# Storing the ring's weights in memory in the order in which the requests read them

## The diff under test

The weights that pass through the ring (`win`, `wout`, `gu2`, `dn2`) are stored differently in device memory. Before, row p of a tile held the data of partition p, so a request read every fourth row: 32 pieces of 8 KB that begin 32 KB apart. Now the 32 rows of request 0 are stored first, then those of request 1, 2 and 3, so that a request reads 256 KB in one piece. The partitions that it writes, its size, the number of requests, their order and all waits are as before. The host lays the data out once, outside the measured time.

```diff
@@ load_ring(r)
                 for q in range(PARTS):
                     j = PARTS * r + q
                     if j >= UNDER_WAY:
                         request_wait(sp, j - UNDER_WAY)
-                    sp.dma_start(slot_of(r)[q:P:PARTS, :], src[q:P:PARTS, :]).then_inc(ring_in[j % UNDER_WAY], 16)
+                    sp.dma_start(slot_of(r)[q:P:PARTS, :], src[q * P // PARTS:(q + 1) * P // PARTS, :]).then_inc(ring_in[j % UNDER_WAY], 16)
@@ lay_out (on the host)
+    def by_request(w):
+        return w.reshape(-1, P // PARTS, PARTS, UNIT).transpose(0, 2, 1, 3).reshape(-1, P, UNIT)
+
@@
-        "win": win.reshape(10, P, UNIT), "wout": w_o.reshape(4, P, UNIT),
-        "gu2": gate_up(a["ffn2_w_gate"], a["ffn2_w_up"]), "dn2": dn2,
+        "win": by_request(win), "wout": by_request(w_o),
+        "gu2": by_request(gate_up(a["ffn2_w_gate"], a["ffn2_w_up"])), "dn2": by_request(dn2),
```

## The program it belongs to

```python
x = x + 0.5 * swiglu(rmsnorm(x, ffn1_norm), ffn1_w_gate, ffn1_w_up, ffn1_w_down)
h = rmsnorm(x, mix_norm)
z = h @ w_in
gb, gc, xv, q, k, v, qi, ki, wi = jnp.split(z, SPLIT_POINTS, axis=-1)
# ... gated convolution of gc * xv; attention over the keys that the indexer picks ...
x = x + jnp.concatenate([conv_out, attn], axis=-1) @ w_out
x = x + 0.5 * swiglu(rmsnorm(x, ffn2_norm), ffn2_w_gate, ffn2_w_up, ffn2_w_down)
```

## Baseline

| | us |
|---|---|
| median of three runs | 547.16 (544.66, 547.16, 568.18) |
| the profiled execution | 544.34 |
| its span on the slowest core (core 5) | 542.5 |
| spans of the 8 cores | 536.5 to 542.5 |
| TensorE busy | 522.3 (96%) |
| VectorE busy | 381.6 (70%) |
| ScalarE busy | 214.5 (40%) |

### One profiled run, no edit

The page is one execution under the profiler, slowest core; times in us unless marked ns, Lnnn a source line. Parts: engine busy times, 40 slices in busy tenths (PEclk is TensorE's granted clock), DMA queues, the critical chain, the costliest instruction groups (busy, mean ns, idle before and its releaser), DMA issues.

```text
span 542.5 us, 13543 instructions; the slowest of 8 cores (536.5 to 542.5 us)
## 1 busy us (share of the span) xinstructions
PE 522.3 (96%) x5611; PEld 473.0 (87%) x5611; DVE 381.6 (70%) x694; ACT 214.5 (40%) x433; POOL 42.4 (8%) x54
## 2 busy tenths in 40 slices
PE   8999999999999999999999999999998999988887
PEld 7788999999999999999999998878778679888887
DVE  3789997979899797979979797794499833322200
ACT  4854644435454454454544544462141341100000
POOL 0010000000000000000000000053124901000000
PEclk9999999999999999999999999999999999989999
DMA  8631533343422233332323312997599999999875
GB/s 217 215 112 48 157 121 114 117 118 116 104 92 77 80 117 118 117 117 85 88 81 100 117 40 79 284 290 234 157 283 276 283 300 306 296 290 268 271 245 175
DMA packets 21981, 90.94 MB, mean 168 GB/s; under 512 B 5152, under 2 KB 6048, under 8 KB 15904
## 3 DMA queue, kind: packets, MB, share of 16 engines
q1 hardware_dynamic: 21632, 90.00, 55.2%
q10 hardware_dynamic: 288, 0.09, 0.1%
HBM read 89.44 MB, written 0.62 MB: 166 GB/s over the span
## 4 chain that ended last, share of the span: by engine, by line
PE 80%; DVE 9%; DMA 7%; issue 2%; ACT 1%; SPq 1%
PE ps L702 11%; PE ps L704 11%; PE ps L703 11%; PE ps L643 11%; PE ps L644 10%; PE ps L645 10%; PE ps L980 10%; DMA ring<-gu 5%; DMA x<-xt 2%; DVE score L1486 2%; DVE top L1485 2%; PE ps L912 1%; PE ps L746 1%; DVE xl L1254 1%; DVE rp L1474 1%
## 5 line engine op out<-in xcount | busy, mean ns | idle before, releaser
L702 PE MATMUL ps<-xt_h,wh 128*128 128x256 f32 x288 | 81.4, 283 | 0.6 <-ACT snap L1032 0.6
L704 PE MATMUL ps<-xt_h,wl 128*128 128x256 f32 x288 | 81.5, 283 | 0.0
L703 PE MATMUL ps<-xt_l,wh 128*128 128x256 f32 x288 | 81.5, 283 | 0.0
L643 PE MATMUL ps<-hid,wh 128*128 128x512 f32 x176 | 68.9, 392 | 0.0
L644 PE MATMUL ps<-hid,wh 128*128 128x512 f32 x176 | 68.9, 391 | 0.0
L645 PE MATMUL ps<-hid,wl 128*128 128x512 f32 x176 | 68.5, 389 | 0.0
L703 PE MATMUL ps<-xl,wh 128*128 128x256 f32 x216 | 61.1, 283 | 0.0
L704 PE MATMUL ps<-xh,wl 128*128 128x256 f32 x216 | 61.1, 283 | 0.0
L702 PE MATMUL ps<-xh,wh 128*128 128x256 f32 x216 | 61.1, 283 | 0.0
L702 PEld LDWEIGHTS ps<-xt_h,wh 128*128 128x128 f32 x288 | 55.1, 191 | 2.0 <-issue 0.7
L703 PEld LDWEIGHTS ps<-xt_l,wh 128*128 128x128 f32 x288 | 55.1, 191 | 1.3
(11 more groups left out here) (230 smaller groups left out, 968.0 us busy)
## 6 DMA issues: line engine op xcount, KB each, us to landing
raw<-gu SPq DMA_DIRECT2D x44, 512.0 KB, 5.0
ring<-gu SPq DMA_DIRECT2D x72, 256.0 KB, 5.2
raw_dn<-dn SPq DMA_DIRECT2D x22, 512.0 KB, 5.9
ring<-dn SPq DMA_DIRECT2D x36, 256.0 KB, 5.0
ring<-win SPq DMA_DIRECT2D x28, 256.0 KB, 5.3
ring<-wout SPq DMA_DIRECT2D x16, 256.0 KB, 5.7
x<-xt SPq DMA_DIRECT2D x4, 512.0 KB, 11.0
ring_x<-win SPq DMA_DIRECT2D x8, 256.0 KB, 5.2
```

What stands on the lines that cost most here:

```text
L643: pe.matmul(out, ah, bh, start=first, stop=False)
L702: pe.matmul(out, ah, bh, start=fresh, stop=False, skip_group_check=True)
L703: pe.matmul(out, ah, bl, start=False, stop=False, skip_group_check=True)
L704: mm = pe.matmul(out, al, bh, start=False, stop=last, skip_group_check=True)
```

## Measured

Slower: a run takes 0.51% more time than it did.

| | before | changed |
|---|---|---|
| median, same chip | 546.28 us (8 runs) | 548.77 us (8 runs) |
| ratio, with its 95% interval | | 1.0051 (1.0027 to 1.0075) |
| profiled execution | 544.34 us | 549.53 us |
| its span on the slowest core | 542.5 us (core 5) | 547.6 us (core 4) |
| spans of the 8 cores | 536.5 to 542.5 | 539.2 to 547.6 |

What follows compares the result with a forecast made beforehand. Transfers were taken to bound the last 110 us, with TensorE close behind. The sum was 0 us on the ring, less perhaps 1 us for quicker packets: 546 us median, with 542 us (4% shorter packets) to 552 us (6% longer) named.

Steps and rivals of the forecast that it cites:

- the transfers set the pace of the last 110 us: Second feed-forward's weights through the ring: 16 DMA engines 91 to 99% busy until 520 us, moving 273 to 303 GB/s.
- The room for a gain: TensorE's matmuls from the ring: about 19.7 us is all that faster transfers could give back, part of which would stay.
- The 17.3 us of waiting: TensorE's matmuls from the ring: waiting for nothing the profile shows, most of it taken as ring data just come.
- The forecast of 0 to -1 us: On the ring: 0 us, less perhaps 1 us if packets get slightly quicker, giving a median of 546 us.
- no byte, request, packet or wait changes: Ring requests: no transfer, byte, wait or instruction removed; still 32 partitions of 8 KB, 256 KB; only packet time could move.
- the rate seems to belong to the engines and not to the order of the source: DMA engines: about 300 GB/s at full share with 4 KB pieces, 312 and 296 GB/s in the ring's stage with 8 KB.
- The evidence for that step: First feed-forward, 512 KB requests: down weights in one piece land in 5.9 us, gate and up with gaps in 5.0 us.
- the rate at full share: Rate divided by DMA busy share: 105 GB/s at 0.35 gives 300; the ring's 303 / 0.97 gives 312, 293 / 0.99 gives 296.
- The argument that the requests of a tile are under way together: Ring: a tile's four requests run together, six at a time, so both versions read the same 1 to 1.5 MB stretch.
- The named way to the other side: Engines reading neighbouring rows collide in memory: packets 6% longer, some 100 us bound by transfers grow 6 us, to 552 us.

## Review

### Why the prediction was wrong

- That the transfers set the pace of the last 110 us, with TensorE close behind, was right. TensorE's matmuls are as quick as before (median 232 ns), and in the second feed-forward they waited 11.8 us instead of 9.5 us in the mean of eight cores (two executions of the kernel before, one of the changed kernel at full clock).
- The room for a gain was misread. The 17.3 us of waiting adds the idle time of the matmuls to that of the weight loads, which for the most part stand idle at the same time; on that core the matmuls of the second feed-forward alone waited 9.9 us and those of the projections 1.4 us. So faster transfers could have given back some 11 us and not 19.7 us. The forecast of 0 to -1 us does not rest on it.
- That no byte, request, packet or wait changes was right: 21,632 packets and 90.00 MB in both, and the same instructions.
- The step that failed: "the rate seems to belong to the engines and not to the order of the source", and with it a sum of 0 to -1 us. The order does matter, and the sum is +2.5 to +2.7 us. In a kernel of transfers alone, with six requests under way, a request of 32 rows of 8 KB moved 310.6 GB/s with the rows 32 KB apart and 298.7 GB/s with the rows in one piece, 3.8% less.
- The evidence for that step could not bear it. It compared two loads of the first feed-forward that both read 4 KB rows at most 8 KB apart, and so are both of the near kind (pitches up to 12 KB were slow in the transfers alone), in a stage where the DMA engines were busy for a share of 0.35 and TensorE for all of 160 us, so that slower requests would not have shown in the time. Their landing times even pointed the other way: 5.9 us for the load in one piece and 5.0 us for the one with gaps. And it took the rate at full share, which is the size of a packet over its mean time. That number did stay: the mean 8 KB packet took 424 and 412 ns before and 420 and 421 ns in the changed kernel.
- The argument that the requests of a tile are under way together and cover the same stretch in both versions fell as well: pieces taken in a scattered order, far from each other, moved 302.2 GB/s, near the 298.7 of pieces in order. What counts is how near each other the rows of one request are, which the engines read at the same time.
- The named way to the other side (engines that read neighbouring rows collide in the memory) came nearest to what was measured, though a collision itself is not shown, and it had a wrong price: it was priced by a mean packet 6% longer. What grew is the tail. Packets over 1.5 us went from 0.4% to 1.0% of the 8 KB packets of the second feed-forward, and the 16 engines of a request finish 1.73 us apart instead of 1.58 us.

**The main cause of the measured outcome.** A request that reads its 32 rows in one piece is served more slowly than one that reads them 32 KB apart, and the second feed-forward waits for these requests. When the rows of a request lie close together, the 16 engines get them more unevenly. A request is done when its slowest engine is, and a seventh may start only when the first of six is done, so the quick engines stand idle. In transfers alone with six under way the engines had a packet for 0.95 or 0.96 of the time with one piece and for 0.98 with rows 32 KB apart, in two kernels. This is an estimate from the rate and the mean packet, and by it idle engines make half to three quarters of the loss of about 4%; the rest is a mean packet that was 1 to 2% longer. With twelve under way, in transfers alone, one piece and 32 KB apart moved 334.6 and 333.1 GB/s: the 4.4% between them with six was gone. In the whole kernel the 23.07 MB of the second feed-forward's gate and up weights came in at 279 GB/s instead of 285 and 288 GB/s (from the landings of the ring's tiles, mean of the cores). At these rates they take 82.6 instead of 80.5 us, 2.1 us more, and the stage became 1.9 us longer (59.0 to 60.9 us). With the mixer's weights alone stored the new way the ratio was 1.0009 (0.9986 to 1.0032), so by difference the loss is the second feed-forward's, where TensorE waits for the ring. The stage of the down weights took 29.4 instead of 28.4 us, but 29.1 us too with the mixer's weights alone stored the new way, so this part is not clear of the scatter.

**What is not the cause.** The clock of TensorE: in the first profiled execution of the changed kernel, two cores of one die were granted 0.81 in the last 90 us and the other two 0.83 and 0.82 from 490 us on. But executions with 0.99 or more on all cores took 547.83 us against 545.15 us, the same difference. On that chip a core fell below 0.99 in 5 of 11 executions of the changed kernel and in 1 of 34 of the kernel before; the five took 0.5 us longer than the other six, which is some 0.2 us of the changed kernel's mean.

**What stays open.** Why close rows are served unevenly inside the memory was not measured; that several engines meet in the same part of it is an inference from the distance alone, and whether they are the engines of one core or of several was not tried, since all eight cores read in every run. And in the whole kernel the cure could not be seen, so that the limit of six is shown to be the reason in transfers alone: with twelve under way both layouts were slower than the kernel before (1.0086 stored as before, 1.0101 and 1.0135 stored the new way), the mixer's projections ended 4 us later, and on the chip where both ran the new layout was still 0.0049 behind, within the scatter but as much as with six.

### What to carry to other kernels

Contiguous is not a goal in itself for a load whose rows are already long: with rows of 8 KB, 16 engines on one request and few requests under way, rows 32 KB or more apart moved some 4% more than one piece. When a stage is bound by transfers under a limit of requests, look at the slowest engine of a request and the tail of the packets, not only at the mean packet, which moved by less than it differs from run to run (424 and 412 ns before, 420 and 421 ns changed), or at the median landing, which went from 5.2 to 5.4 us. And check that the stage from which a rate is borrowed was itself bound by transfers.

### What the runs showed of the hardware that was not expected

- The distance of the rows matters: at pitches of 8, 8.25 and 12 KB the 8 KB rows came at 296 to 299 GB/s, at 16 and 32 KB at about 310, at 64 and 88 KB at 317 and 314 GB/s (six requests of 256 KB under way, all eight cores reading). The passes of one kind differ by 3 to 23 GB/s early and late in a kernel, so the order among 16 to 88 KB is not settled.
- Twelve requests of 256 KB under way moved 333 GB/s where six moved 310, with a mean packet of 387 ns instead of 415: six leave 7% of the rate unused in transfers alone. The Trainium skill, "HBM Reference", Specifications (TRN2), puts the share of a core whose neighbour reads too at about 358 GB/s; the runs stayed below that: no kind of pass moved more than 335 GB/s in the mean of the cores.
- More requests under way can still slow a kernel: with twelve, stored as before, the median request of the gate and up weights landed in 7.3 us instead of 5.2 us, and the kernel took 0.9% longer (1.0086, 1.0042 to 1.0129).
